# A hybrid mLSTM and attention layer on 8 cores: each core's positions placed last in its x

**Profiler page.** The page is one execution under the profiler, slowest core; times in us unless marked ns, Lnnn a source line. Parts: engine busy times, 40 slices in busy tenths (PEclk is TensorE's granted clock), DMA queues, the critical chain, the costliest instruction groups (busy, mean ns, idle before and its releaser), DMA issues.

```text
span 567.5 us, 7171 instructions; the slowest of 8 cores (562.4 to 567.5 us)
## 1 busy us (share of the span) xinstructions
PE 460.2 (81%) x3096; PEld 254.1 (45%) x3096; DVE 113.2 (20%) x230; ACT 102.4 (18%) x188; POOL 26.9 (5%) x34
## 2 busy tenths in 40 slices
PE   4999979999999999999997676667667666756665
PEld 4989567878877858344332221212212222212112
DVE  3743544566253000210000000000000000000001
ACT  4741533434423212111000000000000000000000
POOL 0460000100010000120000000000000000000000
PEclk9999989999999999999999989999999998999999
DMA  8999999999999999999999999999999999999993
GB/s 220 326 339 337 327 340 343 325 346 342 333 334 344 334 339 340 341 334 334 337 334 346 340 334 342 342 334 341 346 335 341 340 337 340 344 340 338 340 331 102
DMA packets 27695, 186.72 MB, mean 329 GB/s; under 512 B 3216, under 2 KB 3856, under 8 KB 5648
## 3 DMA queue, kind: packets, MB, share of 16 engines
q1 hardware_dynamic: 27584, 186.19, 97.3%
q10 hardware_dynamic: 80, 0.07, 0.0%
HBM read 185.98 MB, written 0.26 MB: 328 GB/s over the span
## 4 chain that ended last, share of the span: by engine, by line
DMA 55%; PE 38%; DVE 3%; SPq 1%; ACT 1%; issue 1%; POOL 0%; DVEq 0%
DMA raw_late<-weights 18%; DMA raw<-weights 15%; PE bank L790 12%; DMA raw_own<-weights 12%; DMA raw_x<-weights 6%; PE bank L771 6%; DMA area_a<-weights 5%; PE bank L772 5%; PE bank L773 5%; PE bank L815 3%; PE bank L805 3%; PE bank L1069 1%; PE bank L929 1%; DVE w_lo L1195 1%; SPq L439 1%
## 5 line engine op out<-in xcount | busy, mean ns | idle before, releaser
L790 PE MATMUL bank<-raw_late,area_c 128*64 128x512 f32 x280 | 67.8, 601 | 27.2 <-DMA raw_late<-weights 27.1
L790 PE MATMUL bank<-raw_x,area_c 128*64 128x512 f32 x200 | 48.3, 601 | 19.6 <-DMA raw_x<-weights 19.6
L1483 DVE COPY area_e<-bank 128x512 f32<-128x512 f32 x11 | 7.6, 692 | 266.2 <-PE bank L790 266.2
L753 ACT ACTIVATE area_e<-bank 128x512 f32<-128x512 f32 x11 | 6.6, 597 | 250.6 <-PE bank L790 250.6
L790 PE MATMUL bank<-raw,area_c 128*64 128x512 f32 x160 | 40.0, 622 | 14.3 <-DMA raw<-weights 14.3
L790 PEld LDWEIGHTS bank<-raw_late,area_c 128*64 128x64 f32 x280 | 18.6, 136 | 70.6 <-issue 40.3
L790 PE MATMUL bank<-raw_b,area_c 128*64 128x512 f32 x120 | 29.2, 602 | 13.2 <-DMA raw_b<-weights 13.2
L790 PEld LDWEIGHTS bank<-raw_x,area_c 128*64 128x64 f32 x200 | 12.8, 136 | 48.9 <-issue 24.0
L771 PE MATMUL bank<-w_hi,u_store 128*128 128x512 f32 x64 | 26.8, 419 | 3.3 <-DVE w_lo L1195 3.3
L790 PEld LDWEIGHTS bank<-raw,area_c 128*64 128x64 f32 x160 | 11.0, 143 | 40.7 <-issue 26.2
L790 PE MATMUL bank<-area_a,area_c 128*64 128x512 f32 x80 | 20.6, 635 | 9.2 <-DMA area_a<-weights 9.2
(11 more groups left out here) (246 smaller groups left out, 619.7 us busy)
## 6 DMA issues: line engine op xcount, KB each, us to landing
raw_x<-weights SPq DMA_DIRECT2D x45, 1024.0 KB, 32.9
raw<-weights SPq DMA_DIRECT2D x39, 1024.0 KB, 32.3
raw_late<-weights SPq DMA_DIRECT2D x39, 1024.0 KB, 33.1
raw_b<-weights SPq DMA_DIRECT2D x27, 1024.0 KB, 32.6
area_a<-weights SPq DMA_DIRECT2D x14, 1024.0 KB, 32.5
raw_own<-weights SPq DMA_DIRECT2D x7, 1024.0 KB, 32.7
raw_x<-xw SPq DMA_DIRECT2D x7, 324.0 KB, 11.4
area_c<-weights SPq DMA_DIRECT2D x1, 1024.0 KB, 22.0
```

The costliest lines, as they stand in the source:

```text
L753: act.activation(gate_sb, bank[ffn_bank(g, 0)][:, :], ACT.Copy).then_inc(gate_copied, 1)
L790: mm = pe.matmul(ps[T * k:T * k + T, :], tile(k), w[:, k, :], start=start and T * k >= added, stop=stop, skip_group_check=added > 0)
L1483: dve.tensor_copy(up_sb, bank[ffn_bank(g, 1)][:, :]).then_inc(up_copied, 1)
```

**Starting point.**

| | before |
|---|---|
| median of three runs | 568.48 us |
| profiled execution: its time | 569.62 us |
| its span on the slowest core (core 2) | 567.5 us |
| spans of the 8 cores | 562.4 to 567.5 us |
| busy: PE, DVE, ACT, POOL | 460.2, 113.2, 102.4, 26.9 us |
| HBM read, mean rate of DMA | 185.98 MB, 329 GB/s |
| chain that ended last, by engine | DMA 55%, PE 38%, DVE 3% |

**Task.**

```python
u = rms_norm(h, norm1_w)
mq, mk, mv, mo, mi, mf, aq, ak, av = split(u @ w_in)
q, k = silu(causal_short_conv(cat(mq, mk), conv_w, conv_b))   # width 4
i_pre, f_pre = soft_cap(mi + igate_b), soft_cap(mf + fgate_b) # 15 * tanh(z / 15)
hm = mlstm_chunkwise(q, k, mv, i_pre, f_pre)                  # 4 heads
hm = rms_norm(hm, mlstm_norm_w) * sigmoid(mo)
qa, ka = rope(rms_norm(aq)), rope(rms_norm(ak))               # 8 heads of 128
# three causal patterns (128,1), (512,4), (2048,16), weighted by their softmax denominators
ha = rms_norm(dilated_window_attention(qa, ka, av), attn_norm_w)
h = h + cat(hm, ha) @ w_out
u2 = rms_norm(h, norm2_w)
h = h + (silu(u2 @ w_gate) * (u2 @ w_up)) @ w_down            # 5,632 wide
```

**Patch.** A core of group g now gets the 256 positions that end with its own 64, with zeros where they begin ahead of the sequence. Its own 64 columns are then the last of x, and the 68 for the convolution are the last 68, so they are not loaded a second time. The masks, the rotary tables and the gates are laid out by those positions: two small constant tables replace a cap and a factor of -1, and are zero ahead of the sequence. The selection matrix for the own positions becomes a slice of the identity, and its matmuls take one tile in place of two. x takes two slots of `raw_x`, and the third serves weights from the start.

```diff
-XW = S + W
+X_IN_SLOTS = 2
-WINDOWS = ([[(-LEAD, ALWAYS)]] * PIECES + [[(U_DONE, ALWAYS)]] * 3 + [[(-LEAD, ALWAYS)]] * (X_SLOTS - 3 + B_SLOTS)
+WINDOWS = ([[(-LEAD, ALWAYS)]] * PIECES + [[(U_DONE, ALWAYS)]] * X_IN_SLOTS + [[(-LEAD, ALWAYS)]] * (X_SLOTS - X_IN_SLOTS + B_SLOTS)
...
-K_ABS, K_S2, K_WIN, K_GATE = _take(S), _take(T), _take(NJ * W), _take(8)
+K_ABS, K_S2, K_CAP, K_KEEP, K_GATE = _take(S), _take(T), _take(NJ * 8), _take(NJ * MH), _take(8)
...
-    s_all = np.arange(S)[:, None]
+    s_all = (np.arange(S) + T * (group + 1) - S)[:, None]
     d = own[None, :] - s_all
+    causal = (d >= 0) & (s_all >= 0)
...
-        x_in = raw_x[:, 0:KD * XW].rearrange("p (t c) -> p t c", t=KD)
+        x_in = raw_x[:, 0:KD * S].rearrange("p (t c) -> p t c", t=KD)
-        own_of = window_of[:, :, HALO:W]
+        own_of = con[:, K_ID + T:K_ID + P]
...
-                if PIECES <= slot < PIECES + 3 and before is None:
+                if PIECES <= slot < PIECES + X_IN_SLOTS and before is None:
...
-                    for j in range(NJ):
-                        pe.matmul(bank[6][:, S:XW], r1[:, j:j + 1].broadcast_to([P, P]), window_of[:, j, :], start=j == 0,
-                                  stop=j == NJ - 1)
                     for i in range(2):
-                        for j in range(NJ):
-                            mm = pe.matmul(bank[6][T * i:T * i + T, XW:XW + 1], own_of[:, j, :], r1[:, j:j + 1],
-                                           start=j == 0, stop=j == NJ - 1)
+                        mm = pe.matmul(bank[6][T * i:T * i + T, S:S + 1], own_of, r1[:, 1:2], start=True, stop=True)
...
-                    dve.tensor_tensor(u_own[:, :, :], x_in[:, :, S:XW], n1[:, :].unsqueeze(2).broadcast_to([P, KD, W]),
+                    dve.tensor_tensor(u_own[:, :, :], x_in[:, :, S - W:S], n1[:, :].unsqueeze(2).broadcast_to([P, KD, W]),
...
-                    dve.tensor_scalar(lg, z, GATE_CAP, None, ALU.mult).then_inc(g_capped, 1)
+                    dve.tensor_tensor(lg, z, con[:, K_CAP:K_CAP + NJ * 8], ALU.mult).then_inc(g_capped, 1)
...
-        window = np.concatenate([np.zeros((HALO, D), np.float32), x_half])[T * group:T * group + W]
+        own_last = np.concatenate([np.zeros((S - T, D), np.float32), x_half])[T * group:T * group + S]
```

More of the change, by code:

```diff
@@ L175, in constants @@
     c[:, K_LOW:K_LOW + P] = r[:, None] > r[None, :]
-    s_all = np.arange(S)[:, None]
+    s_all = (np.arange(S) + T * (group + 1) - S)[:, None]
     d = own[None, :] - s_all
-    seen = ((d >= 0) & (d <= 128)) * 1 + ((d >= 0) & (d % 4 == 0)) * 1 + ((d >= 0) & (d % 16 == 0)) * 1
+    causal = (d >= 0) & (s_all >= 0)
+    seen = (causal & (d <= 128)) * 1 + (causal & (d % 4 == 0)) * 1 + (causal & (d % 16 == 0)) * 1
     def by_tile(a):
         return a.reshape(NJ, P, a.shape[1]).transpose(1, 0, 2).reshape(P, NJ * a.shape[1])
-    c[:, K_UP:K_UP + NJ * T] = by_tile(d >= 0)
+    c[:, K_UP:K_UP + NJ * T] = by_tile(causal)
     c[:, K_ABS:K_ABS + S] = np.tile(np.where(seen.T > 0, np.log(np.maximum(seen.T, 1.0)) * AD ** 0.5, NEG), (2, 1))
@@ L188, in constants @@
     c[:, K_GATE:K_GATE + 8] = (r[:, None] % 32) == np.arange(8)[None, :]
-    window = group * T - HALO + np.arange(W)
-    c[:, K_WIN:K_WIN + NJ * W] = by_tile(window[None, :] == s_all)
+    c[:, K_CAP:K_CAP + NJ * 8] = by_tile(GATE_CAP * (s_all >= 0) * np.ones((1, 8)))
+    c[:, K_KEEP:K_KEEP + NJ * MH] = by_tile(-1.0 * (s_all >= 0) * np.ones((1, MH)))
     inv = (np.float32(10000.0) ** (-np.arange(0, AD, 2, dtype=np.float32) / np.float32(AD))).astype(np.float32)
     ang = (np.arange(S, dtype=np.float32)[:, None] * inv[None, :]).astype(np.float64)
+    ang_all = ang[np.maximum(s_all[:, 0], 0)]
     for j in range(NJ):
-        c[:, K_COSK + 64 * j:K_COSK + 64 * j + 64] = np.cos(ang[j * P:(j + 1) * P])
-        c[:, K_SINK + 64 * j:K_SINK + 64 * j + 64] = np.sin(ang[j * P:(j + 1) * P])
+        c[:, K_COSK + 64 * j:K_COSK + 64 * j + 64] = np.cos(ang_all[j * P:(j + 1) * P])
+        c[:, K_SINK + 64 * j:K_SINK + 64 * j + 64] = np.sin(ang_all[j * P:(j + 1) * P])
     c[:, K_COSQ:K_COSQ + 64] = np.tile(np.cos(ang[own]), (2, 1))
@@ L255, in build @@
         area_f = raw_own[:, KD * W:KD * W + 4 * W + 4 * T]
-        r_row = raw_own[:, KD * W + 4 * W + 4 * T:KD * W + 4 * W + 4 * T + XW + 1]
+        r_row = raw_own[:, KD * W + 4 * W + 4 * T:KD * W + 4 * W + 4 * T + S + 1]
         small = sb("small", [P, 224])
@@ L321, in build @@
         m_diag = rows[:, 3 * S:3 * S + MH * T].rearrange("p (h t) -> p h t", h=MH)
-        r_own = r_row[:, XW:XW + 1]
+        r_own = r_row[:, S:S + 1]
         ident = con[:, K_ID:K_ID + P]
@@ L327, in build @@
         up_to = con[:, K_UP:K_UP + NJ * T].rearrange("p (j t) -> p j t", j=NJ)
-        window_of = con[:, K_WIN:K_WIN + NJ * W].rearrange("p (j w) -> p j w", j=NJ)
-        own_of = window_of[:, :, HALO:W]
+        own_of = con[:, K_ID + T:K_ID + P]
         used = [0]
@@ L639, in _ @@
                 if s == OWN_AT + 1:
-                    act.activation(x_own, x_in[:, :, S + HALO:XW], ACT.Copy).then_inc(own_kept, 1)
+                    act.activation(x_own, x_in[:, :, S - T:S], ACT.Copy).then_inc(own_kept, 1)
                 if s == SPREAD_AT + 1:
                     act.wait_ge(r_spread, 1)
-                    act.activation(r_row[:, :], bank[6][:, 0:XW + 1], ACT.Copy).then_inc(r_copied, 1)
+                    act.activation(r_row[:, :], bank[6][:, 0:S + 1], ACT.Copy).then_inc(r_copied, 1)
                 if s == Z_AT + 1:
@@ L986, in mixer_stages @@
                     pe.wait_ge(m_negated, 1)
-                    picks, m_v = own_of, neg_m.rearrange("p (j n i) -> p j n i", j=NJ, i=2)
-                    for j in range(NJ):
-                        pe.matmul(bank[7][0:MH, 0:T], neg_m[:, MH * j:MH * j + MH], picks[:, j, :], start=j == 0, stop=j == NJ - 1)
+                    m_v = neg_m[:, MH:2 * MH].rearrange("p (n i) -> p n i", i=2)
+                    pe.matmul(bank[7][0:MH, 0:T], neg_m[:, MH:2 * MH], own_of, start=True, stop=True)
                     for i in range(2):
-                        for j in range(NJ):
-                            mm = pe.matmul(bank[7][T * i:T * i + T, T:T + MP], picks[:, j, :], m_v[:, j, :, i],
-                                           start=j == 0, stop=j == NJ - 1)
+                        mm = pe.matmul(bank[7][T * i:T * i + T, T:T + MP], own_of, m_v[:, :, i], start=True, stop=True)
                     mm.then_inc(m_picked, 1)
@@ L1266, in mixer_stages @@
                     dve.tensor_tensor(conv_q, bank[2][:, 0:4 * W].rearrange("p (c t) -> p c t", c=4),
-                                      r_row[:, S:XW].unsqueeze(1).broadcast_to([P, 4, W]), ALU.mult).then_inc(q_scaled, 1)
+                                      r_row[:, S - W:S].unsqueeze(1).broadcast_to([P, 4, W]), ALU.mult).then_inc(q_scaled, 1)
                 if s == Q_TAPS_AT:
@@ L1299, in mixer_stages @@
                     settle(dve.tensor_tensor(lf, ln_f, c_f, ALU.add))
-                    settle(dve.tensor_scalar(lf, lf, -1.0, None, ALU.mult))
+                    settle(dve.tensor_tensor(lf, lf, con[:, K_KEEP:K_KEEP + NJ * MH], ALU.mult))
                     for j in range(NJ):
@@ L1564 @@
         x_half, norm1, params, weights = by_half[half]
-        window = np.concatenate([np.zeros((HALO, D), np.float32), x_half])[T * group:T * group + W]
+        own_last = np.concatenate([np.zeros((S - T, D), np.float32), x_half])[T * group:T * group + S]
         in_maps.append({
-            "xw": np.ascontiguousarray(np.concatenate([k_tiles(x_half.T), k_tiles(window.T)], axis=2)
-                                       .reshape(P, IN_CH, CHUNK, XW).transpose(1, 0, 2, 3)),
+            "xw": np.ascontiguousarray(k_tiles(own_last.T).reshape(P, IN_CH, CHUNK, S).transpose(1, 0, 2, 3)),
             "norm1": norm1,
```

**After the run.** The edit hardly moved the run time (-0.38%).

Over 20 runs each, the changed kernel takes 565.68 us, the kernel before 568.23 us (medians); the ratio is 0.9962, 95% interval 0.995 to 0.9973, or 2.2 us less (1.5 to 2.8). The profiled execution took 567.21 us, its slowest core (core 7) 565.2 us against 567.5 us. On the chips of the experiments most executions had cores whose clock was granted lower for a part of the run, so there the numbers are median spans of the cores with a mean granted clock of at least 0.965, beside the same cores of the kernel before in the same session, with 95% intervals from resampling the executions. A span is some 2 us under the time of its execution, as the two numbers of the profiled one show.

The account below looks back on a forecast made before the run. Load volume was taken to bound the kernel, its end being bytes over rate plus a fixed head and tail. With 600 KB fewer giving back 1.7 to 1.8 us and the rest nothing, 566.7 us was likeliest, range 565.0 to 568.5.

Parts of the forecast that it names:

- Loads bound the kernel, and the end is bytes over rate plus a fixed head and tail: Whole kernel: load volume sets the time, with DMA engines busy 1.00 to 1.02 and moving 330 to 340 GB/s.
- TensorE only follows: In the FFN: TensorE, busy 66 of 100 us, follows the loads and does not set the time.
- 600 KB are 1.8 to 1.9 us, of which 1.7 to 1.8 come back: Load queue: 544 KB less of x and 56 KB less of constants, at 330 to 340 GB/s, save 1.7 to 1.8 us.
- the discount: Load queue: packets get smaller but no fewer, so a fixed cost each would cut 1.8 to 1.9 to 1.7 to 1.8 us.
- A longer queue gains nothing: Start of the kernel: one more free slot gains nothing, as the load queue is never empty.
- New slots might leave the queue dry (570.5 us): Later weight pieces: one late slot holds back all behind it; a queue dry for some 4 us gives about 570.5 us.
- The dropped selection matmuls are off the path: Input stage: dropping these matmuls gains nothing, as the same full load queue sets the pace there.

**Why the prediction was right, and where it was off.**

The main cause is the bytes: the change takes 600 KB out of a load queue that is full from 10 us to near the end. With the 600 KB put back as loads that nothing reads, and the third slot of x's ring kept from weights as before, the median span of a core was 0.45 us under the kernel before (1.2 us under to 0.2 us above); with the bytes gone and the slot still kept back it was 1.6 us shorter (0.75 to 2.25), 2.05 us under before (1.45 to 2.55). The kernel went from 568.23 to 565.68 us, ratio 0.9962 (0.995 to 0.9973); 566.7 us was forecast, range 565.0 to 568.5 us. Whether the gain is above 0.3%, between which sides the forecast divided most of its chances (0.52 and 0.41), was close: it is 0.38%, and the interval reaches from 0.27 to 0.5%.

- *Loads bound the kernel, and the end is bytes over rate plus a fixed head and tail.* It held: the DMA share after is 0.97 to 1.01 from 10 to 550 us in every stretch, at 338 to 340 GB/s in the FFN, and 2,048 KB more in the FFN, which nothing but the end waits for, made the median span of a core 7.85 us longer (7.15 to 8.4), 1.65 us more than bytes over rate gives. The Trainium skill's HBM Reference (Specifications (TRN2)) gives each core about 358 GB/s when both cores of a pair stream; the trace's 338 to 340 GB/s lie 5 to 6% under that. That TensorE only follows was read in the FFN; from 20 to 300 us it is busy 272.9 of 280 us after the change, beside a DMA share of 1.00, so there it has little room.
- *600 KB are 1.8 to 1.9 us, of which 1.7 to 1.8 come back, as smaller packets may carry a fixed cost.* The gain was 2.2 us by the slowest core (1.5 to 2.8), and by the median span of a core 2.05 us with the third slot kept back (1.45 to 2.55): the forecast term is low by some 0.4 us, but it lies inside both intervals, with the discount and without it. So whether a packet has a fixed cost, and whether that cost stays when packets get smaller, is not shown; a discount of 0.1 us is too small for these runs. With 1,024 KB more of x, in as many packets as the changed kernel sends (and the third slot kept back), the median span of a core was 2.9 us longer (2.15 to 3.35), for 3.1 us by the bytes.
- *The forecast lay 1.0 us above the measured median.* 0.25 us of it is the start: the median before was 568.48 us over 3 runs and 568.23 us over 20. About 0.4 us is the gain, 2.2 us by the ratio for 1.8 us. The rest is the difference between the two medians (2.55 us) and the ratio. Whether the 0.4 us is the layout, the shorter matmuls or the measurement's spread stays open, as what they leave with the bytes put back (0.45 us) has zero in its interval. The median span of all cores is 565.9 us in the one profiled execution before and 561.6 us in the 20 executions after; that is 4.3 us, more than the bytes give, but one execution before can't settle it.
- *A longer queue gains nothing.* It held as far as the runs tell: with the third slot of x's ring kept from weights until x is used, the median span of a core was still 2.05 us under the kernel before (1.45 to 2.55), and with the slot free, on another chip, 2.2 us under (1.6 to 4.25).
- *New slots might leave the queue dry (570.5 us).* It did not happen: the DMA share stays at 0.97 or more from 10 to 550 us, and SyncE's longest wait for a slot is 11.6 us in both traces.
- *The dropped selection matmuls are off the path.* Nothing speaks against it: with them dropped and the bytes put back, what is left of the gain, 0.45 us, has zero in its interval. The forecast says nothing of the zeros, and no saving by them shows: over the 20 runs of the changed kernel, cores 0 and 1, whose x begins with 192 columns of zeros, have median spans of 561.5 and 561.55 us, cores 6 and 7, which have none, 562.1 and 561.5 us.

**What to carry to other kernels.**

Where the DMA share reads 1.0 nearly from start to end, look for loads of what is on the core already, and price them as bytes over the rate of the full stretch: here 600 KB at 340 GB/s, 1.8 us, for a measured 2.2 us. This kernel paid for bytes that nothing reads wherever they stood: 2.9 us for 1,024 KB early in the stream, 7.85 us for 2,048 KB late. One more free slot brought it nothing that the intervals show. To try such a cause, load bytes that nothing reads, which leaves slots, order and arithmetic as they are.

**What was not expected.**

The queue doesn't drain evenly. After the change the DMA engines of the slowest core are 0.47 busy from 550 to 556 us and 0.06 busy from 556 to 560 us, and yet the piece that the last matmuls wait for frees them only at 557.74 us. In the kernel before, with that piece at 559.45 us, the shares were higher, also at the same distance from its landing (0.72 from 551.71 to 557.71 us, 0.12 in the 4 us behind):

```profile
550.00:556.00 6.00, 3.92 (x32) 1.52 (x32) 1.10 (x2) 0.00 (x0) 0.00 (x0) 1.00 0.86 279
556.00:560.00 4.00, 2.90 (x14) 0.90 (x14) 0.02 (x1) 0.00 (x0) 0.00 (x0) 1.00 0.28 114
```

So the piece is still held back when, by the mean share, about one of the 16 engines is at work. It costs little at this step, as TensorE had sat idle for only 0.53 us when the piece came:

```profile
557.74 1.94 PE L793 MATMUL bank<-raw_own,area_c 128*64 128x512 f32 x8 [0.53 <-DMA raw_own<-weights]
```

The Trainium skill, in DMA: Bandwidth & Descriptors (Why a DMA increments its semaphore by 16 and not by 1), says that one DMA runs on up to 16 engines that finish independently, and that only the full count means that all its data has landed; the two shares after the change, beside the late landing, agree with that. The spread between the cores of one execution, 560.2 to 565.2 us with the same bytes on each, is larger than the whole gain.
